# Tail rows of an expert's down product: four column tiles and one 128x256 copy

### Which function is being tuned?

```python
D_MODEL = 1024; N_EXPERTS = 32; TOP_K = 2; D_EXPERT = 256
def hierarchical_moe(xn, ...):
    t = xn.reshape(-1, shape[-1])                       # (T, 1024)
    ...
    combine = ...                                       # (T, 32), 2 nonzeros per row
    for e in range(N_EXPERTS):
        hdn = jax.nn.silu(t @ w_gate[e]) * (t @ w_up[e])        # (T, 256)
        out = out + (hdn * combine[:, e:e + 1]) @ w_down[e]     # (T, 1024)
```

### What was edited?

For the last 32 rows of an expert item, the 1024 output columns are split into four parts of 256. Part j is computed in the 32-column tile j of the array (`tile_position=(0, 32 * j)`) and lands on PSUM partitions 32j to 32j+31 of bank 6. One ScalarE copy of 128x256 takes all four, and the store puts the four parts back side by side in `ys`. Overflow items keep their code.

```diff
@@ -852,7 +852,7 @@
             sil = [sb(st_, "sil%d" % i, [128, 2, CAP], F32) for i in range(2)]
             hd = [sb(st_, "hd%d" % i, [128, 2, CAP], BF16) for i in range(2)]
             ym = [sb(st_, "ym%d" % i, [128, D], F32) for i in range(2)]
-            yh = [sb(st_, "yh%d" % i, [T2, D], F32) for i in range(2)]
+            yh = [sb(st_, "yh%d" % i, [128, 256], F32) for i in range(2)]
             yo = [sb(st_, "yo%d" % i, [128, D], F32) for i in range(2)]
             item_no = {it: k for k, it in enumerate(items)}
             rows_of = lambda kind: CAP if kind == "m" else 128
@@ -888,7 +888,8 @@
                         sp.wait_ge(m_ym, 32 * l + i + 1)
                         sp.dma_start(out=ys[i * 128:(i + 1) * 128, :], in_=ym[p][:].bitcast(I32)).then_inc(d_ym[p], 16)
                         sp.wait_ge(m_y6, k0 + k + 1)
-                        sp.dma_start(out=ys[4096 + i * T2:4096 + (i + 1) * T2, :], in_=yh[p][:].bitcast(I32)).then_inc(d_yh[p], 16)
+                        sp.dma_start(out=ys[4096 + i * T2:4096 + (i + 1) * T2, :].rearrange("t (j d) -> j t d", j=4),
+                                     in_=yh[p][:].bitcast(I32)).then_inc(d_yh[p], 16)
                 for p in range(2):
                     sp.wait_ge(d_ym[p], 256 * (l + 1))
                     sp.wait_ge(d_yh[p], 256 * (l + 1))
@@ -989,14 +990,20 @@
                                 ins = pe.matmul(psum[4 + half][:, :], lhsT=hd[k % 2][:, f, 0:128], rhs=w_[:, col:col + 512],
                                                 start=(f == 0), stop=(f == 1))
                         ins.then_inc(m_dm, 1)
-                    a, b = (128, CAP) if kind == "m" else (0, 128)
                     if k:
                         pe.wait_ge(m_y6, k0 + k)
-                    for half in range(2):
+                    if kind == "m":
                         for f in range(2):
-                            col = 4096 + f * 1024 + half * 512
-                            ins = pe.matmul(psum[6 + half][0:b - a, :], lhsT=hd[k % 2][:, f, a:b], rhs=w_[:, col:col + 512],
-                                            start=(f == 0), stop=(f == 1))
+                            for j in range(4):
+                                col = 4096 + f * 1024 + j * 256
+                                ins = pe.matmul(psum[6][32 * j:32 * j + 32, 0:256], lhsT=hd[k % 2][:, f, 128:CAP], rhs=w_[:, col:col + 256],
+                                                start=(f == 0), stop=(f == 1), tile_position=(0, 32 * j))
+                    else:
+                        for half in range(2):
+                            for f in range(2):
+                                col = 4096 + f * 1024 + half * 512
+                                ins = pe.matmul(psum[6 + half][:, :], lhsT=hd[k % 2][:, f, 0:128], rhs=w_[:, col:col + 512],
+                                                start=(f == 0), stop=(f == 1))
                     ins.then_inc(m_dt, 1)
 
                 XT(0)
@@ -1040,7 +1047,7 @@
                     if kind == "m":
                         if i >= 2:
                             act.wait_ge(d_yh[i % 2], 256 * l + 16 * (i // 2))
-                        act.activation(out=yh[i % 2][:], in_=ps[0:T2, 3072:4096], func=AF.Copy).then_inc(m_y6, 1)
+                        act.activation(out=yh[i % 2][:], in_=psum[6][:, 0:256], func=AF.Copy).then_inc(m_y6, 1)
                     else:
                         if i >= 2:
                             act.wait_ge(d_yo[i % 2], arrived(l, i - 2, 2, NOV[0]))
```

### What does the profiler show before the change?

The page is one execution under the profiler, slowest core; times in us unless marked ns, Lnnn a source line. Parts: engine busy times, 40 slices in busy tenths (PEclk is TensorE's granted clock), DMA queues, the critical chain, the costliest instruction groups (busy, mean ns, idle before and its releaser), DMA issues.

```text
span 2114.0 us, 34392 instructions; the slowest of 8 cores (2076.0 to 2114.0 us)
## 1 busy us (share of the span) xinstructions
PE 1418.9 (67%) x11459; PEld 989.5 (47%) x11459; DVE 803.8 (38%) x2072; ACT 774.8 (37%) x1286; POOL 526.7 (25%) x551
## 2 busy tenths in 40 slices
PE   0599998346676777337888877877625677677733
PEld 0588786234555555223344433442314455555532
DVE  0468787721222222122333354443542122222256
ACT  0355554212222232233554455453312232323343
POOL 2000101252222231333333222220125232322161
PEclk9999999768888898756788788886767898888956
DMA  9920103458999899661111101000245999999786
GB/s 169 275 97 12 40 23 69 122 125 160 198 195 192 165 195 195 145 138 43 43 43 43 43 21 43 21 21 10 64 116 110 207 205 199 208 197 196 147 259 218
DMA packets 93777, 262.73 MB, mean 124 GB/s; under 512 B 33945, under 2 KB 44569, under 8 KB 84776
## 3 DMA queue, kind: packets, MB, share of 16 engines
q0 software_dynamic: 58384, 188.56, 46.1%
q1 hardware_dynamic: 35224, 71.98, 9.7%
HBM read 514.28 MB, written 111.67 MB: 296 GB/s over the span
## 4 chain that ended last, share of the span: by engine, by line
PE 42%; DMA 27%; DVE 9%; issue 7%; ACT 7%; POOL 3%; SPq 2%; POOLq 1%; another core or an unknown queue 1%; DVEq 0%; ACTq 0%
DMA sb_wov<-wcat,sb_o_rw 20%; PE psb L973 8%; PE psb L585 7%; PE psb L1267 4%; PE psb L1309 3%; PE psb L1356 3%; PE psb L998 3%; PE psb L263 2%; PE psb L602 2%; PE psb L937 2%; PE psb L1358 2%; SPq L184 2%; DMA sb_arena<-wcat,sb_o_rw 2%; DMA sb_cw<-cw 1%; PE psb L989 1%
## 5 line engine op out<-in xcount | busy, mean ns | idle before, releaser
L1073 DVE TENSOR_TENSOR sb_hd<-psb,sb_sil 128x320 bf16<-128x320 f32 (+1 forms) x128 | 58.6, 458 | 603.6 <-PE psb L973 562.7
L585 PE MATMUL psb<-sb_xnA,sb_arena 128*128 128x256 bf16 (+1 forms) x1728 | 189.5, 269 | 4.9 <-DVE sb_xnA L727 3.4
L973 PE MATMUL psb<-sb_xU,sb_arena 128*128 128x128 bf16 x1056 | 92.8, 268 | 143.6 <-DMA sb_arena<-wcat,sb_o_rw 137.6
L161 POOL DMA_INDIRECT xs<-sb_xr,sb_slot x66 | 66.3, 1004 | 484.5 <-DVE sb_slotw L423 427.5
L585 PEld LDWEIGHTS psb<-sb_xnA,sb_arena 128*128 128x128 bf16 x1728 | 161.3, 99 | 24.3 <-issue 7.1
L973 PE MATMUL psb<-sb_xT,sb_arena 128*128 128x160 bf16 x2048 | 154.4, 234 | 13.8 <-ACT sb_xT L1019 7.9
L1027 ACT ACTIVATE sb_sil<-psb 128x320 f32<-128x320 f32 (+1 forms) x128 | 52.5, 410 | 300.5 <-PE psb L973 296.7
L973 PEld LDWEIGHTS psb<-sb_xT,sb_arena 128*128 128x128 bf16 x2048 | 142.1, 98 | 40.6 <-issue 40.6
L973 PEld LDWEIGHTS psb<-sb_xU,sb_arena 128*128 128x128 bf16 x1056 | 86.5, 124 | 158.9 <-issue 158.9
L973 PE MATMUL psb<-sb_xU,sb_wov 128*128 128x128 bf16 x992 | 84.5, 263 | 102.1 <-DMA sb_wov<-wcat,sb_o_rw 100.9
L1375 ACT ACTIVATE sb_PT<-psb 128x1024 bf16<-128x1024 f32 x64 | 65.3, 1021 | 219.5 <-PE psb L1358 219.2
(11 more groups left out here) (230 smaller groups left out, 2877.2 us busy)
## 6 DMA issues: line engine op xcount, KB each, us to landing
sb_arena<-wcat POOLq DMA_DIRECT2D x64, 1536.0 KB
ys<-sb_ym SPq DMA_DIRECT2D x64, 512.0 KB
sb_xg<-xs SPq DMA_DIRECT2D x64, 256.0 KB
xs<-sb_xr POOLq DMA_DIRECT2D x1, 10240.0 KB, 108.0
sb_h<-xT POOLq DMA_DIRECT2D x8, 1024.0 KB, 69.1
ys<-sb_yh SPq DMA_DIRECT2D x64, 128.0 KB
outT<-sb_ob SPq DMA_DIRECT2D x8, 1024.0 KB, 4.5
sb_arena<-w_in POOLq DMA_DIRECT2D x8, 768.0 KB, 31.8
```

Source lines behind the costliest of these rows:

```text
L161: return pool.indirect_dma_start(out=table, out_offset=bass.IndirectOffsetOnAxis(ap=index, axis=0), in_=in_, in_offset=None, bounds_check= ...
L585: ins = pe.matmul(ph(bank + part // 2, part % 2, n), lhsT=wcol(j, c, part), rhs=xn[ti % 2][:, c, :n], start=(c == 0), stop=(c == NCH - 1))
L973: ins = pe.matmul(psum[bank][:, f * n:(f + 1) * n], lhsT=w_[:, col:col + 128], rhs=x_[:, c, 0:n], start=(c == 0), stop=(c == NCH - 1))
```

### What were the times without the change?

| what | before |
|---|---|
| time, median of 3 runs | 2119.93 us (2106.95 to 2146.54) |
| profiled execution, its own time | 2115.08 us |
| its span (slowest core; all cores 2076.0 to 2114.0 us) | 2114.0 us |
| TensorE matmul busy | 1418.9 us, 67% |
| VectorE / ScalarE busy | 803.8 us, 38% / 774.8 us, 37% |
| DMA queue q0 (issued by GpSimd) | 188.56 MB, 46.1% of 16 engines' span |
| DMA queue q1 (issued by SyncE) | 71.98 MB, 9.7% |
| chain that ended last | TensorE 42%, DMA 27%; the load of `wov` alone 20% |
| L998 matmul, 512 columns | x388, 381 ns each |
| L1043 copy of `yh`, 32x1024 | x64, 1011 ns each |

### What did the forecast say?

The prediction took the DMA engines to bound the expert phases. It counted 5 us saved by earlier weight loads against 6 us added by the store's shorter pieces, +1 us in sum: 2121 us, from 2100 to 2144 us.

### Did it help?

New time over old: 1.0175, so slower.

| what | before | after |
|---|---|---|
| time, median | 2116.3 us (4 runs, 2106.95 to 2146.54) | 2150.36 us (4 runs, 2144.21 to 2158.39) |
| ratio to before, 95% interval | | 1.0175 [1.0142, 1.0209] |
| profiled execution, its own time / its span | 2115.08 / 2114.0 us | 2158.39 / 2157.3 us |
| TensorE / ScalarE busy | 1418.9 / 774.8 us | 1384.3 / 731.4 us |
| packets of queue q1 | 35224 | 40600 |

The change made the kernel slower, by 1.75%, some 37 us. The ratio leaves out the slowest run before (2146.54 us), which was in the chip's slower state; with it the medians lie 34 us apart. TensorE and ScalarE have less to do than before, and yet the time is longer. So time was lost in waits.

What follows compares the result with a forecast made beforehand.

Steps and rivals of the forecast that it cites:

- DMA engines set the pace: Expert phases: DMA engines busy all the time in two layer 1 stretches (1.02, 1.01), TensorE mostly waiting for weights.
- The saving on the engines: Tail of each expert item: matmuls from 1.04 to perhaps 0.26 us, copy from 1.01 to 0.38 us.
- I count 5 us: Weight-load loop: loads issued 0.78 us earlier join full queues, so of at most 25 us only 5 us is gained.
- 90 us of engine time: Tail matmuls and copy: 0.78 and 0.63 us less for each of 64 expert items, on engines that have slack.
- 96 more packets cost 2.8 us over 16 engines: Tail store on q1: a quarter of 117 ns fixed per packet, 0.18 us a store, 11 us in all, 6 us counted.
- The way to slower that was named: Tail store: each 1 KB packet takes the full 117 ns, 37 us over 64 stores, giving 2157 us.

### Why was the prediction wrong?

The prediction was 2121 us, no change, from 2100 to 2144 us; measured were 2150.36 us against 2116.3 us, a ratio of 1.0175 [1.0142, 1.0209].

**The main cause.** The new store of the tail rows begins its access pattern with the four column parts, so by its packet count it runs on 4 of the 16 DMA engines, with 32 pieces of 1 KB on each, where the old one had 2 pieces of 4 KB on each of 16. On these four engines SyncE's queue falls behind, the store lands too late for a ring of two buffers (one took 36.20 us; before, 18.6 us was the longest on the same core). ScalarE's copy waits for it, 273.8 us at 35 of 64 copies, and so do the next down product (174.0 us) and the weight load behind that. With four buffers in place of two and the store left as it is, the ratio fell to 1.0046. With the same product, the same copy and the same 128 pieces, but as four stores that use all 16 engines, the kernel took 2099.26 us against 2107.26 us, a ratio of 0.9969 [0.9938, 1.0001]. The shape of the store thus costs 1.0175 / 0.9969, 2.1% or some 43 us: an estimate, since the two ratios were measured in different sets of runs.

**"DMA engines set the pace" in the expert phases: right before, not after.** From 1640 to 1980 us, in layer 1, their share on core 7 was 1.01 before and is 0.92 in the changed kernel, where weight loads are issued late; with four stores of 32 rows it is 0.99. The shares of the profile before are means over 16 engines, and so couldn't show the limit that took over: one queue on a few engines.

**The saving on the engines: right.** The product was to go from 1.04 to perhaps 0.26 us and took 0.40; the copy was to go from 1.01 to 0.38 us and took 0.384. The Trainium skill, "TensorEngine Tiling (Array Packing)", section "Tiling Modes", says that tiles load weights and multiply independently of each other; the 0.40 us for eight matmuls agrees.

**"I count 5 us" of the 90 us of engine time saved: not contradicted.** With the store on all engines, all that the change saves, less the cost of three more stores an item, came to 0.3%, some 6.5 us, with an interval from none to 13 us. So most of the 90 us did vanish, but the interval is too wide to confirm 5 us.

**The step that failed: "96 more packets cost 2.8 us over 16 engines", 6 us in all.** It spread the pieces over 16 engines and priced them by engine time; the whole cost of the store's new shape came to some 43 us. The pieces sat on 4 engines, and engine time wasn't the price: the share of the queue stayed 9.7%. Pieces of 1 KB on all 16 engines gave 0.9958 [0.9914, 1.0002], and 4 engines with 8 pieces of 4 KB each gave 0.9983 [0.9958, 1.0009]; only many pieces on few engines cost. With two stores of 64 pieces, each of outer dimension 2, the ratio was 1.036. The second half of the step was missing altogether: that the store's landing frees a buffer, and that the ring of two gives it about two items, some 25 us. In the profile before, no copy waited for a store, and the prediction put nothing on the landing.

**The way to slower that was named: near in number, wrong in cause.** It gave 2157 us from 117 ns of engine time for every short piece. Measured was 2150 us, but that is coincidence: the run with short pieces on all engines has as many of them and isn't slower (0.9958).

**The lower clock came with the waits.** The changed kernel has a mean granted clock of 0.807 on its slowest core, against 0.825 before. The expert items' gate and up products take 234 ns a matmul in both. Only the product that waits for bank 6, the overflow items' down product, takes longer, 437 and 429 ns against 379 (for weights in `arena` and in `wov`), 12 us in all; with the four stores, where it hardly waits, it takes 385 and 379 ns again, and the clock on the slowest core is 0.818. So the clock looks like a small part of the loss at most; no run separates it from the waits.

### What carries over to other kernels?

Read a store's access pattern for its outermost dimension before pricing its bytes, and count the pieces that each engine gets. Here 4 engines with 8 pieces each cost nothing, and 4 with 32 cost 2.1%. Where the layout forces a small outer dimension, split the store so that each part has a larger one: four stores of outer dimension 32 cost nothing. Splitting as such doesn't help: two of outer dimension 2 cost 3.6%. In every kernel here the packet count of a queue gave the number of engines away: pieces plus one packet for each engine a store uses. When a change alters a store, ask when its buffer must be free again, and not only what the transfer costs: here the share of engine time stayed the same and the landing decided.

### What did the runs show of the hardware?

**The lateness belonged to the queue, not to the four engines.** Moved from SyncE's queue to ScalarE's, the very same store (132 packets, 4 engines) brought the ratio from 1.0175 to 1.0007 [0.9983, 1.0031], and the 128-row store on SyncE's queue landed after a median of 14.7 us where it took 18.1, the row loads after 6.8 us where they took 20.8 (on the slowest core of each run). A third queue on the same engines moved the same pieces without the loss. The Trainium skill, "DMA: Bandwidth & Descriptors", section "Queues, rings and completion order", says that an engine goes round the queues it has work for, and takes a packet of several descriptors from each in turn; this run fits that. Its section "Issuing engines are not separate DMA queues" says that issuing from several engines at once saves only the time to issue. The 1.7% gained here is not SyncE's plain issue time: with four stores an item it issued 256 tail stores at a median of 477 ns, for 64 at 518 ns, and the kernel wasn't slower. By that measurement another queue gave more than the section allows, unless the gain came from SyncE no longer being held up in an issue, which no run separates.

**An issue on a queue that is behind can take long.** SyncE's issue of a row load took 319 ns at least, and up to 13972 ns in the changed kernel (2639 ns at most on any core before), up to 15672 ns with the tail store as two of outer dimension 2, and 1118 ns with the store on ScalarE's queue.

**What stays open.** That GpSimd's large weight packets are what the short pieces wait behind is a guess; no run took the weight loads away. That the two stores of outer dimension 2 use the same two engines was inferred from the doubled loss, a part of which ran through SyncE's long issues. The 0.46% that four buffers leave has an interval from 0.1% to 0.83%, so its size is uncertain.
